# The order of work around a LayerNorm between two matmul stages

**Profiler page.** The page is one execution under the profiler, slowest core; times in us unless marked ns, Lnnn a source line. Parts: engine busy times, 40 slices in busy tenths (PEclk is TensorE's granted clock), DMA queues, the critical chain, the costliest instruction groups (busy, mean ns, idle before and its releaser), DMA issues.

```text
span 821.5 us, 12193 instructions
## 1 busy us (share of the span) xinstructions
PE 802.6 (98%) x4964; PEld 782.4 (95%) x4964; DVE 565.4 (69%) x507; ACT 374.5 (46%) x571; POOL 265.4 (32%) x159
## 2 busy tenths in 40 slices
PE   6999999999999999999999999899999999999996
PEld 4899999999999999999999998899999999999996
DVE  6589999999989959959959987952529222212225
ACT  6622483483482482482482588932427212221221
POOL 5325446446446546546547722010110000000000
PEclk9999999999999999999999999999999999999998
DMA  8311112112212202202202210433191111111047
GB/s 275 83 53 52 58 46 79 65 40 64 87 30 77 77 26 77 79 24 77 81 23 77 77 52 1 158 104 102 33 331 47 52 51 52 39 38 51 26 148 274
DMA packets 78737, 65.44 MB, mean 80 GB/s; under 512 B 2587, under 2 KB 71835, under 8 KB 78706
## 3 DMA queue, kind: packets, MB, share of 16 engines
q1 hardware_dynamic: 77776, 63.91, 24.2%
q0 software_dynamic: 928, 1.12, 0.5%
q10 hardware_dynamic: 2, 0.00, 0.0%
HBM read 51.77 MB, written 13.25 MB: 79 GB/s over the span
## 4 chain that ended last, share of the span: by engine, by line
PE 91%; DVE 5%; ACT 1%; DMA 1%; issue 1%; SPq 0%; POOL 0%; DVEq 0%; ACTq 0%
PE ps L745 29%; PE ps L746 29%; PE ps L747 29%; PE ps L778 2%; DMA x_in<-in_x_prompt 1%; PE ps L989 1%; DVE conv_out L1768 1%; DVE x_norm L1574 1%; DVE rg_x L1675 0%; DVE sqs L1779 0%; DVE act_lo L1583 0%; DVE conv_out L1788 0%; PE ps L769 0%; DVE rb L1686 0%; ACT sq_junk L1089 0%
## 5 line engine op out<-in xcount | busy, mean ns | idle before, releaser
L745 PE MATMUL ps<-act_hi,w_hi 128*128 128x352 f32 (+5 forms) x1320 | 433.0, 328 | 1.7 <-DVE act_lo L1583 1.3
L747 PE MATMUL ps<-act_hi,w_lo 128*128 128x352 f32 (+5 forms) x1320 | 427.5, 324 | 0.0
L746 PE MATMUL ps<-act_lo,w_hi 128*128 128x352 f32 (+2 forms) x1128 | 365.6, 324 | 0.0
L1643 DVE SCALAR_TENSOR_TENSOR ps<-cv_in,par_cv,ps 128x1086 f32<-128x1086 f32 x232 | 313.9, 1353 | 7.8
L745 PEld LDWEIGHTS ps<-act_hi,w_hi 128*128 128x128 f32 x1320 | 248.2, 188 | 8.2 <-issue 7.0
L747 PEld LDWEIGHTS ps<-act_hi,w_lo 128*128 128x128 f32 x1320 | 248.2, 188 | 0.1
L746 PEld LDWEIGHTS ps<-act_lo,w_hi 128*128 128x128 f32 x1128 | 212.1, 188 | 0.2
L594 POOL TENSOR_TENSOR w_lo<-wstage,w_hi 128x1024 fp32r<-128x1024 f32 x40 | 97.4, 2450 | 75.6 <-ACT w_hi L1078 75.5
L1078 ACT ACTIVATE w_hi<-wstage 128x1024 fp32r<-128x1024 f32 x63 | 65.7, 1054 | 101.4 <-PE ps L747 89.6
L1563 DVE TENSOR_TENSOR w_lo<-wstage,w_hi 128x1024 fp32r<-128x1024 f32 x24 | 30.3, 1262 | 60.6 <-ACT w_hi L1078 60.6
L745 PE MATMUL ps<-act_lo,w_hi 128*128 128x416 f32 (+2 forms) x192 | 63.4, 330 | 0.0
(11 more groups left out here) (197 smaller groups left out, 813.6 us busy)
## 6 DMA issues: line engine op xcount, KB each, us to landing
wstage<-in_w_in SPq DMA_DIRECT2D x40, 512.0 KB, 3.9
wstage<-in_w_out SPq DMA_DIRECT2D x16, 512.0 KB, 3.6
silu_spill<-silu_gc SPq DMA_DIRECT2D x8, 528.0 KB, 2.7
yr_spill<-y_rg SPq DMA_DIRECT2D x8, 528.0 KB, 2.8
silu_l<-silu_spill SPq DMA_DIRECT2D x8, 528.0 KB, 4.0
yr<-yr_spill SPq DMA_DIRECT2D x1, 4224.0 KB, 14.5
wstage<-in_cv_w_pw SPq DMA_DIRECT2D x8, 512.0 KB, 4.8
x_in<-in_x_prompt SPq DMA_DIRECT2D x7, 512.0 KB, 6.3
```

The source lines that it names most:

```text
L745: pe.matmul(out, wh, xh, start=start, stop=False)
L746: pe.matmul(out, wh, xl, start=False, stop=False)
L747: return pe.matmul(out, wl, xh, start=False, stop=stop)
L1643: STT(out=acc, in0=src, scalar=w, in1=acc, op0=ALU.mult, op1=ALU.add).then_inc(taps, 1)
```

**Timings so far.**

- time, median of 3 runs (lowest, highest): 823.29 us (823.0, 824.45)
- time of the profiled execution: 823.27 us
- span of the profile: 821.5 us
- granted TensorE clock, share of full: 0.995
- TensorE busy: 802.6 us (98%)
- VectorE, ScalarE, GpSimd busy: 565.4, 374.5, 265.4 us
- chain of waits: TensorE, VectorE, ScalarE: 91%, 5%, 1%

**Task.**

```python
def hybrid_layer(...):
    xn = rms_norm(x, pre_g)
    u = jnp.einsum('btd,de->bte', xn, w_in)
    xr, gr, cv_v, cv_g, gc = jnp.split(u, ...)
    xr, rg_buf_new = causal_dwconv(xr, rg_buf, rg_cw, rg_cb)          # width 4: the short taps
    hr, rg_h_new = rg_lru(xr, rg_h, ...)                              # h = a*h + b, b = sqrt(1 - a^2) * (i*x): root, b, scan
    y_r = hr * jax.nn.silu(gr)
    v = cv_v * jax.nn.sigmoid(cv_g)
    v, cv_buf_new = causal_dwconv(v, cv_buf, cv_cw, cv_cb)            # width 31
    v = jax.nn.silu(layer_norm(v, cv_lg, cv_lb))                      # the norm of this change
    y_c = (jnp.einsum('btc,ce->bte', v, cv_w2) + cv_b2) * jax.nn.silu(gc)
    y = jnp.einsum('btm,md->btd', jnp.concatenate([y_r, y_c], axis=-1), w_out)
    return x + rms_norm(y, post_g), ...
```

**Patch.** The eighth square goes to buffer 4 in place of 2, and waits for VectorE's first addition in place of GpSimd's last. ScalarE makes it directly behind the seventh; the root of tile 6 comes behind the silu of the first two gc chunks; the silu of the third gc chunk comes behind the high part of v tile 0; the silu of the third gr chunk comes behind that of v tile 1. On VectorE the b product, the scan and the saved state of tile 6 come behind all four additions, the last three short taps of tile 7 behind all low parts, and the low parts of the first two pointwise weights each one place earlier or beside another neighbour. TensorE's wait for the gc silus moves from ahead of the pointwise projection to ahead of its second output tile.

```diff
--- before.py
+++ after.py
@@ -125,9 +125,9 @@
 
 
 
-SQ_SLOT = [0, 1, 2, 3, 1, 4, 3, 2]
+SQ_SLOT = [0, 1, 2, 3, 1, 4, 3, 4]
 SQ_POOL = [(0, 1, 2), (2, 3, 4), (0, 2, 4)]
-SQ_DVE = [(1, 4, 6), (3, 2, 8), (1, 3, 8), (0, 1, 8)]
+SQ_DVE = [(1, 4, 6), (3, 4, 8), (1, 3, 8), (0, 1, 8)]
 
 DER_STEPS = 22
 
@@ -939,12 +939,12 @@
 
             pe.wait_ge(ln_rstd, 3)
             pe.wait_ge(late_los, LATE_PW + 2)
-            pe.wait_ge(gc_read, 2 * KT)
             for k in range(KT):
                 pe.wait_ge(v_lo, 2 * k + 2)
                 for e in range(2):
                     if k == 0 and e == 1:
                         pe.wait_ge(gr_read, 2 * KT + 1)
+                        pe.wait_ge(gc_read, 2 * KT)
                     for j in range(3):
                         mm = pw_product(e, k, j)
                     if k == KT - 1:
@@ -1371,26 +1371,26 @@
             def centred_square(k):
 
                 act.wait_ge(centred, k + 1)
-                if k in (4, 6, 7):
-                    act.wait_ge(sq_paired, {4: 1, 6: 2, 7: 3}[k])
+                if k in (4, 6):
+                    act.wait_ge(sq_paired, {4: 1, 6: 2}[k])
+                elif k == 7:
+                    act.wait_ge(sq_added, 1)
                 A(sqs[:, SQ_SLOT[k], :], conv_out[:, k, :], ACT.Square).then_inc(squared, 1)
 
             for k in range(3):
                 centred_square(k)
             rg_input_end(c, 1, n + 3, False, LAST_BANK["x"])
-            for k in range(3, KT - 1):
+            for k in range(3, KT):
                 centred_square(k)
-            root(c - 1)
             act.preload_act_table(ACT.Silu)
             act.wait_ge(proj, n + 8)
             act.wait_ge(sgc_out, 16 * c)
             silu_pair(silu_gc[:, 0:2 * OCH], LAST_BANK["gc"][0], gc_read)
-            centred_square(KT - 1)
+            root(c - 1)
             act.wait_ge(w_loaded[0], 16 * 21)
             w_hi_part(0, 0)
+            act.wait_ge(w_loaded[1], 16 * 21)
             act.wait_ge(proj, n + 9)
-            silu_chunk(silu_gc[:, 2 * OCH:TO], LAST_BANK["gc"][2], gc_read)
-            act.wait_ge(w_loaded[1], 16 * 21)
             w_hi_part(1, 1)
             act.preload_act_table_set("natural_log_exp_and_others")
 
@@ -1430,9 +1430,11 @@
 
             normed_silu(0)
             normed_high(0)
+            act.wait_ge(proj, n + 9)
+            silu_chunk(silu_gc[:, 2 * OCH:TO], LAST_BANK["gc"][2], gc_read)
             last_silu(0)
+            last_silu(1)
             normed_silu(1)
-            last_silu(1)
             last_silu(2)
             normed_high(1)
             for k in range(2, KT):
@@ -1768,20 +1770,18 @@
                 TT(t, t, ps[:, MEAN_BANK:MEAN_BANK + 3, 0:C_CH], ALU.subtract).then_inc(centred, 1)
             q_part(c - 1)
             for n, (p, q, squares) in enumerate(SQ_DVE):
-                if n == 1:
-                    b_part(c - 1)
-                    scan(c - 1, 0)
-                    save_h(c - 1)
                 dve.wait_ge(squared, squares)
                 dve.wait_ge(sq_added, n)
-                if n == 1:
+                if n == len(SQ_DVE) - 1:
                     dve.wait_ge(sq_paired, len(SQ_POOL))
                 TT(sqs[:, p, :], sqs[:, p, :], sqs[:, q, :], ALU.add).then_inc(sq_added, 1)
-            for k in range(1, RW):
-                rtap(c, 1, k)
+            b_part(c - 1)
+            scan(c - 1, 0)
+            save_h(c - 1)
             dve.wait_ge(gr_read, 2 * c)
             TT(y_rg[:, 0:SEQ], rb[:, META:META + SEQ], y_rg[:, 0:SEQ], ALU.mult).then_inc(y_done, 1)
             TT(y_rg[:, SEQ:TO], rb[:, R_SAMPLE:R_SAMPLE + DEC], y_rg[:, SEQ:TO], ALU.mult).then_inc(y_done, 1)
+            w_lo_part(0, 0, N_PW + 1)
             dve.wait_ge(ln_rstd, 4)
 
             def normed(k):
@@ -1795,15 +1795,16 @@
 
             for k in range(2):
                 normed(k)
-            w_lo_part(0, 0, N_PW + 1)
+            w_lo_part(1, 1, N_PW + 2)
             normed_low(0)
-            w_lo_part(1, 1, N_PW + 2)
             for k in range(2, 4):
                 normed(k)
             for k in range(1, KT):
                 normed_low(k)
                 if k + 3 < KT:
                     normed(k + 3)
+            for k in range(1, RW):
+                rtap(c, 1, k)
             w_lo_part(2, 0, N_PW + 3)
 
             def pw_out(k):
```

**After the run.** Change in run time: -0.47%.

The changed kernel takes 819.43 us (median of 6 runs, 818.55 to 819.86) against 823.09 us for the kernel before beside it (6 runs, 822.6 to 824.45). The ratio is 0.9953, 95% interval 0.9940 to 0.9965: 3.7 us faster, and clear of the noise.

What follows compares the result with a forecast made beforehand. TensorE was taken to bound the kernel, with 91% of the chain of waits its own. Of 3.7 us of stops 3.4 is won, less 0.6 of new wait: 2.8 us, giving 820.5 us, range 819.6 to 822.2.

Steps and rivals of the forecast that it cites:

- v tile 1: Its low part ends near 520.0, TensorE asks at 519.7: 0.3 us of the 0.4 us wait stays.
- The first stop: TensorE's 1.6 us wait for the last addition of squares goes; additions end near 502.9, some 4 us before TensorE asks.
- The second stop: TensorE's 1.7 us wait for the second pointwise weight's low part goes: ready near 514.3, TensorE there at about 516.6.
- A new wait: First pointwise output ends near 541.0, TensorE wants its banks at 540.4: 0.6 us of new wait.
- All low parts: On VectorE they end near 534.4; then come taps 4.1 and the third weight 1.2, to 539.7.
- The way to the other side: ScalarE's longer row holds v tile 1 at its old time; taps delay the first pointwise output about 1 us: 824.2 us.

**Why the prediction was right in its mechanism and too small in its sum.**

The kernel took 819.43 us where 820.5 was forecast, and lies just below the lower end of the range, 819.6. The way was right, the gain was 3.7 us and not 2.8. Another 0.2 us of the miss is the starting point: the forecast counted down from 823.29 us, and the kernel before took 823.09 beside the changed one. All times in the norm stage below that are compared between the two kernels count from the first matmul of the mean, at 481.50 us before and 480.43 after.

The main cause of the gain: TensorE bounds the kernel and twice stood still for VectorE in the norm stage, once for the last addition of squares and once for the low part of the second pointwise weight. Both stops are gone. Laid on the first matmul of the mean, TensorE begins the third output tile of the pointwise projection after 58.68 us instead of 62.37, and what follows takes as long as before (277.59 and 277.63 us).

- The first stop was forecast to vanish, as the last three additions would end some 4 us before TensorE asks. They ended at 502.88 on the trace of after, 2.7 us before it asks at 505.57. The margin was smaller, the step right: the additions began when forecast, but took 5.08 us and not 4.07, as the first of them met one of GpSimd's. That made VectorE's row behind them 1 us later, and it came out just in time: the first weight's low part ended at 509.23, the reciprocal root at 509.31.
- The second stop was forecast to vanish because the three short taps (4.1 us) are no longer in VectorE's way. Right: with the taps alone put back in their old place the kernel took 824.44 us, slower than before (823.06), though the additions stayed early and TensorE no longer stopped at the variance; it stopped for 3.2 us ahead of the pointwise projection instead. About 0.8 us of that time is a stretch at half the clock behind the stop; without it this kernel would be near the kernel before. With the taps alone moved it took 822.0 us, a gain of 1.1 us. So all the rest without the taps wins about nothing, the taps alone 1.1 us, and everything together 3.7 us: the additions release the reciprocal root, and the taps' going lets VectorE be ready to use it. A third part has a share that no run shows: the second weight's low part now comes ahead of that of v tile 0. With the taps alone moved it was the last thing that the pointwise projection waited for, and 0.67 us was still lost there.
- v tile 1 (the second channel tile of the projection's input) was forecast to hold TensorE for 0.3 us of its former 0.4, counted as idle time. Counted so, the stop went from 0.45 to 0.09 us, and from start to start the loss went from 0.61 to 0.25 us: 0.36 us was won by either count, not 0.1.
- A new wait of 0.6 us at the third output tile was forecast, since the taps would fill VectorE's idle time there. It came, with 0.45 us of idle time, or 0.61 us lost from start to start (that this equals the forecast's 0.6 is chance, as the forecast counted idle time). But the kernel before already lost 0.23 us at this place, with the taps elsewhere and in no list, so only 0.38 us was given back. With the taps moved on behind that output, the trace shows the 0.38 us won again; the time, 819.43 us, does not resolve it.

The step that failed is the sizing of the terms, in two ways that weigh about the same. First, the forecast took the stops from their idle times, as 1.6, 1.7 and 0.4 us. An idle time starts at the drawn end of a matmul, 0.32 us behind its start, whereas the next could have started after 0.16 us; so a stop that goes gives back 0.16 us more, and 0.08 us more behind it. The two large stops were worth 1.79 and 1.90 us, not their idle 1.55 and 1.66: 0.5 us more. Second, the work behind the reciprocal root came earlier than forecast. The low part of v tile 1 was to end 38.5 us behind the mean's first matmul (520.0) and ended after 37.8, 0.7 us sooner, as its high part did; TensorE asked for it only 0.5 us sooner, so the stop shrank and 0.3 us more was won there. All low parts were to end after 52.9 us (534.4) and ended after 52.2; with that, and with what the kernel before already lost there, the give-back was 0.38 and not 0.6 us, 0.2 us less. With these, less 0.1 us of rounding, 2.8 becomes 3.7 us.

The way to the other side that was named, ScalarE holding v tile 1 at its old time, did not come: its high part started 2.6 us earlier on the common mark (515.67 behind 480.43, 519.33 behind 481.50). Of that, 1.8 us is the reciprocal root, which began so much earlier with the variance; for the rest, ScalarE no longer waits 1.23 us for VectorE's first product, and pays for it with one more gate silu in its row.

**What to carry to other kernels.**

When a bound engine stops twice for the same second engine, look at that engine's row of work between the two: taking away the first stop alone may only make the second longer, as the 3.2 us with the taps put back, and work that nobody waits for yet has to leave the row too. Put it where that engine is idle, but take the size of the gap as it will be after the change: VectorE had 4.47 us free ahead of the first pointwise output before, but 3.53 us in the kernel with the taps moved on, and the taps take 4.1. Where a matmul waits for several operands, see in the rows of the engine that makes them which one ends last, and put that one first. Size a stop of TensorE by the distance from start to start, less the spacing in the unbroken stream, and not by its idle time.

**What the runs showed of the hardware.**

- One longer stop can cost more than itself. In the kernel with the taps put back, the granted clock fell to 0.50 for about 3.2 us, some 1.4 us after TensorE had resumed from a stop of 3.2 us; the matmuls directly behind the stop were still spaced at 0.16 us. None of the stops of up to 2.0 us from start to start was followed by such a fall: behind those of 1.87 and 1.98 us in the kernel before, the granted clock stayed at 1.00. The runs with the taps put back also spread more (822.82 to 825.53 us). Only the one of 823.9 us was read in stretches, but the mean granted clock is known for all ten: 0.991 in the five slowest (824.7 us and over) and 0.993 or 0.994 in the others, the one read among them. That the slower ones ran at the low level for longer is a guess; no trace shows it.
- VectorE and GpSimd hold each other up. In the changed kernel the addition at 497.80 took 2.30 us and not 1.29, as GpSimd was in one of its own, and ended 1.14 us behind it. GpSimd's own took 3.40 us instead of 2.11, having started while VectorE was adding:

```profile
495.56 3.40 POOL L729 TENSOR_TENSOR sqs<-sqs 128x1086 f32<-128x1086 f32 x1
497.80 2.30 DVE L1777 TENSOR_TENSOR sqs<-sqs 128x1086 f32<-128x1086 f32 x1 [1.24 <-ACT sqs L1378]
```

  The Trainium skill, "SBUF — State Buffer", section "Who interferes with whom", says that VectorE and GpSimd share one pair of ports, held by one of them at a time, and that a VectorE instruction with two inputs in SBUF contends with a GpSimd instruction that reads SBUF. The durations here agree in the main: both engines add two tiles of squares, and each time the one that began second took longer than alone. Of GpSimd's 1.29 us more, 1.01 us is the time for which VectorE was still adding; the other 0.28 us is not explained. It cost nothing in the end: TensorE came to the variance 2.7 us behind the last addition, and VectorE's row was done at 509.23, just ahead of the reciprocal root at 509.31.
